# The first weight pieces are asked for when three rows of x have landed, in place of seven

### What is the reference?

```python
mod_ctx = (jax.nn.silu(c_ctx) @ w_ada[l] + b_ada[l])[None, :]
mod_lat = jax.nn.silu(c) @ w_ada[l] + b_ada[l]
...
sh1, sc1, g1, sh2, sc2, g2 = jnp.split(mod[:, None, :].astype(x.dtype), 6, axis=-1)
h = rmsnorm(x, p['norm1_g']) * (1.0 + sc1) + sh1
mix, new_states = mixer(h, states, p, pos)      # begins with proj = h @ p['w_in']
x = x + g1 * mix
h = rmsnorm(x, p['norm2_g']) * (1.0 + sc2) + sh2
x = x + g2 * conv_ffn(h, p)
```

### Which lines change?

The semaphore of the first rows of x now covers rows 0 to 2 in place of rows 0 to 6, and GpSimd waits for it before it asks for the pieces. The other rows count on the second semaphore. ScalarE waits for both, thus for all eight rows, as before. No instruction and no byte is added or taken away.

```diff
@@ sp_program
             for kc in range(8):
-                e.dma_start(out=xT[:, kc, 0:1024], in_=xT_d[kc * 128:(kc + 1) * 128, 0:1024]).then_inc(*tick(f"ld_x0{kc // 7}", kc, by=16))
+                e.dma_start(out=xT[:, kc, 0:1024], in_=xT_d[kc * 128:(kc + 1) * 128, 0:1024]).then_inc(*tick(f"ld_x0{int(kc > 2)}", kc, by=16))
@@ act_first
-                    q.wait_ge(*at("ld_x00", 6))
+                    q.wait_ge(*at("ld_x00", 2))
                     q.wait_ge(*at("ld_x01", 7))
```

### Where does the old version spend its time?

The page is one execution under the profiler, slowest core; times in us unless marked ns, Lnnn a source line. Parts: engine busy times, 40 slices in busy tenths (PEclk is TensorE's granted clock), DMA queues, the critical chain, the costliest instruction groups (busy, mean ns, idle before and its releaser), DMA issues.

```text
span 1687.8 us, 31204 instructions; the slowest of 8 cores (1662.2 to 1687.8 us)
## 1 busy us (share of the span) xinstructions
PE 1382.9 (82%) x10820; PEld 955.1 (57%) x10866; DVE 1113.4 (66%) x1718; ACT 972.0 (58%) x1646; POOL 461.1 (27%) x511
## 2 busy tenths in 40 slices
PE   2587856789999987689998774578999997978997
PEld 0344544468886554448744443355888754544873
DVE  3686578568886256448768648875788734664864
ACT  4465766575666366336655676565666554653662
POOL 2251015303433202214433301340334320041440
PEclk9788977899999989799999998699999999979998
DMA  9741246673424621889763113648223353128965
GB/s 219 120 101 38 48 71 126 103 121 51 69 43 74 114 39 24 147 142 174 132 106 71 35 29 75 129 86 150 50 52 61 58 92 67 27 56 132 174 124 182
DMA packets 37305, 156.60 MB, mean 93 GB/s; under 512 B 5792, under 2 KB 9120, under 8 KB 27424
## 3 DMA queue, kind: packets, MB, share of 16 engines
q0 software_dynamic: 23184, 130.65, 45.5%
q1 hardware_dynamic: 12960, 23.23, 4.1%
q10 hardware_dynamic: 1008, 0.73, 0.2%
HBM read 271.84 MB, written 13.39 MB: 169 GB/s over the span
## 4 chain that ended last, share of the span: by engine, by line
PE 62%; DVE 12%; ACT 10%; issue 9%; DMA 5%; POOL 1%; DVEq 0%; SPq 0%; ACTq 0%; another core or an unknown queue 0%; POOLq 0%
PE psd L1255 28%; PE psd L664 11%; DMA wbuf<-wpk 4%; PE psd L1222 4%; PE psd L864 3%; DVE cacc L1981 2%; PE psd L821 2%; ACT Sbf L1440 1%; PE psd L874 1%; PE psd L714 1%; DMA xT<-xT 1%; DVE xT L2208 1%; DVE Am L1872 1%; DVE xc L1956 1%; PE psd L978 1%
## 5 line engine op out<-in xcount | busy, mean ns | idle before, releaser
L1255 PE MATMUL psd<-h2T,wbuf 128*128 128x258 bf16 x4224 | 474.4, 274 | 8.3 <-DVE h2T L1941 8.3
L1255 PEld LDWEIGHTS psd<-h2T,wbuf 128*128 128x128 bf16 x4224 | 411.6, 98 | 71.4 <-issue 9.9
L1736 ACT ACTIVATE uacc<-psd,pk 128x512 f32<-128x512 f32 x264 | 205.1, 777 | 181.4 <-PE psd L1255 181.0
L2402 POOL TENSOR_TENSOR actT<-uacc,uacc 128x512 bf16<-128x512 f32 x132 | 167.7, 1271 | 311.1 <-ACT uacc L1726 306.2
L664 PE MATMUL psd<-actT,wbuf 128*128 128x512 bf16 x1031 | 234.8, 385 | 7.0 <-DVE xT L2208 3.2
L544 POOL DMA_DIRECT2D wbuf<-wpk x156 | 86.2, 555 | 543.3 <-PE psd L1222 86.8
L2284 DVE SCALAR_TENSOR_TENSOR uacc<-psd,pk,uacc 128x512 f32<-128x512 f32 x264 | 198.1, 750 | 53.3 <-ACT uacc L1736 39.7
L2286 DVE SCALAR_TENSOR_TENSOR uacc<-psd,pk,uacc 128x512 f32<-128x512 f32 x264 | 198.2, 751 | 28.9 <-DVE uacc L2284 1.8
L2208 DVE SCALAR_TENSOR_TENSOR xT<-psd,modT,xT 128x512 f32<-128x512 f32 (+1 forms) x112 | 74.6, 670 | 171.1 <-PE psd L664 119.9
L664 PEld LDWEIGHTS psd<-actT,wbuf 128*128 128x128 bf16 x1056 | 104.2, 99 | 130.2 <-issue 14.0
L1981 DVE SCALAR_TENSOR_TENSOR cacc<-psd,pk,cacc 128x512 f32<-128x512 f32 x126 | 92.9, 748 | 16.3 <-ACT cacc L1519 6.7
(11 more groups left out here) (274 smaller groups left out, 2202.5 us busy)
## 6 DMA issues: line engine op xcount, KB each, us to landing
wbuf<-wpk POOLq DMA_DIRECT2D x76, 1024.0 KB, 14.4
wbuf<-wpk POOLq DMA_DIRECT2D x32, 704.0 KB, 8.9
wbuf<-wpk POOLq DMA_DIRECT2D x24, 768.0 KB, 8.9
yT<-yo SPq DMA_DIRECT2D x24, 256.0 KB, 2.1
o_ssd<-Sst SPq DMA_DIRECT2D x12, 384.0 KB, 4.4
xT<-xT SPq DMA_DIRECT2D x8, 512.0 KB, 11.8
wbuf<-wpk POOLq DMA_DIRECT2D x8, 512.0 KB, 8.2
wbuf<-wpk POOLq DMA_DIRECT2D x16, 256.0 KB, 8.0
```

The costliest lines, as they stand in the source:

```text
L1255: ins = e.matmul(out=pair(pd[u % 4])[:, s2, 0:258], lhsT=wv[:, kc, j * 128:(j + 1) * 128], rhs=B.h2T[:, kc, 2 * p + s2, :], start=(kc == 0 ...
L1736: e.activation(out=ua[:], in_=pair(pd[u % 4])[:, :, 1:257], func=AF.Identity, scale=pk[:, l, wc:wc + 1], bias=pk[:, l, wb:wb + 1]).then_in ...
L2402: e.tensor_tensor(out=B.actT[:, fc, p * 512:(p + 1) * 512].rearrange("p (a b) -> p a b", a=2), in0=B.uacc[(2 * i + 1) % 8][:], in1=B.uacc[ ...
```

### How fast was the old version?

| | |
|---|---|
| time, median of 3 runs | 1687.67 us (1681.66 to 1792.29) |
| time of the profiled execution | 1689.34 us |
| its span (slowest core, core 6) | 1687.8 us |
| spans of the 8 cores | 1662.2 to 1687.8 us |
| PE busy | 1382.9 us (82%) |
| DVE busy | 1113.4 us (66%) |
| ACT busy | 972.0 us (58%) |
| POOL busy | 461.1 us (27%) |
| HBM read, written | 271.84 MB, 13.39 MB |

### Faster or slower?

New time over old: 1.0027, so close to no change.

The changed kernel took 1692.61 us (median of 12 runs, 1688.17 to 1866.42) beside 1686.32 us for the kernel before (12 runs). The ratio is 1.0027, with a 95% interval of 1.0016 to 1.0039: 4.6 us slower (0.0027 of 1686.32 us; 2.7 to 6.6 us by the interval). Both medians contain some disturbed executions, which the ratio leaves out. So the change is within 2%, but it is a small loss clear of the noise, where a small gain was forecast.

The account below looks back on a forecast made before the run. The prediction took the fully busy DMA engines to bound the kernel ahead of TensorE's first projection. Its terms, 0 for v, 0 to -2 us for hT and 0 to +2 us for late x, gave about -1 of 1687.67: 1686 us, range 1679 to 1693.

Parts of the forecast that it names:

- GpSimd can ask for the pieces 6 to 7 us earlier: GpSimd's issue of the weight pieces at 20.77 us: the third row of x lands 6 to 7 us before it.
- The DMA engines are full, so the v piece lands no earlier: Ahead of TensorE's v projection at 58.27 us: same bytes, no idle DMA time, so its weights still land near 58 us.
- x lands 7 to 12 us later: Weight pieces and x share the engines, so the squares, begun at 22.15 us, begin some 7 to 12 us later.
- ScalarE's 11.19 us of idle time absorb that: ScalarE, idle 11.19 us before the first hT activation at 48.72 us, has room for the later squares.
- 0 for v: Term for the weights of TensorE's v projection: they still land near 58 us, a change of 0.
- 0 to -2 us for hT: Term for the twelve last hT activations, 8.57 us: an earlier modulation could let them end up to 2 us sooner.
- 0 to +2 us for late x: Term for the later landing of x on the shared DMA engines: a cost of 0 to +2 us.
- the 25.3 us that the small S0 load needed: Sign from the small S load, 25.3 us while pieces streamed: a load sharing the engines with them gets the smaller part.
- The strongest way to the other side: x lands 15 us late, 4 us more than ScalarE's idle time; hT ends 4 us later, kernel takes 1691 us.
- The range, 1679 to 1693 us, and within 2%: Whole kernel: 1686 us predicted; chance 0.98 within 2%, 0.01 faster and 0.01 slower by over 2%.

### Why was the prediction wrong?

**The main cause of the loss is the late position table ctab, not the late x.** The loads that SyncE asks for, x and then ctab, share the DMA engines with the weight pieces once GpSimd asks for these. With the wait on three rows, ctab landed at 43.2 us in place of 24.6 us. VectorE builds the decay tables from it, in its program ahead of the norm's products (tmpx), so these began at 53.2 us in place of 34.1 us, and the first hT activation at 57.4 in place of 48.9 us. With x nearly as late (squares, the first use of x, at 32.8 us; 34.0 in the changed kernel and 22.5 before) but nobody waiting for ctab in layer 0, which leaves the positions out of its decays, hT began at 49.9 us and the kernel took 1.0000 times the time before (0.9985 to 1.0015), where the changed kernel took 1.0027 (1.0016 to 1.0039). Each ratio is against the kernel before on the same chip.

Point by point:

- *GpSimd can ask for the pieces 6 to 7 us earlier.* It did so 8.2 us earlier.
- *The DMA engines are full, so the v piece lands no earlier.* Nearly right. The engines were full, but what landed ahead of the v piece was not the same: S0, the last load of SyncE's queue, landed near 34 us before and near 61 us after. With nobody waiting for ctab, v's first matmul began at 56.2 us, 1.6 us earlier than before (57.8). In the changed kernel nothing of this was won: v began at 58.4 us and waited for hT, no longer for a weight piece.
- *x lands 7 to 12 us later.* Right: 11.6 us.
- *ScalarE's 11.19 us of idle time absorb that.* Right for x to within 0.5 us. With the tables out of the way there are 17.2 us from the squares to the first hT activation and 4.5 us more to the last twelve. Before, these twelve began at 55.3 us, so the squares may begin up to 33.6 us, 11.1 us later than they did, before the twelve slip. With the squares 20.0 us later (ctab asked for ahead of row 3 of x) GpSimd's clear of Sbf, which waits for the last hT, slipped by 8.9 us, just what is over 11.1 us; with the squares 10.3 us later and nobody waiting for ctab it came 0.8 us earlier.
- *Sum: 0 for v, 0 to -2 us for hT, 0 to +2 us for late x.* This is the step that failed: the sum has no term for what stood in the queue behind x. (Its two ranges are also centred on 0 us; the step from there to -1 us has no working.) The prediction took the 25.3 us that the small S0 load needed as a sign of how little a load gets beside the weight pieces, but S0 stands behind x, ctab and the ropes in its queue, and ctab was delayed in the same way. The prediction followed the weights and x, and took the idle time of ScalarE for the whole reserve. ctab slipped by 18.6 us, more than x in front of it, and the reserve that it used was VectorE's: before, VectorE's first tmpx was ready at 34.1 us for an hT that could begin at 48.9 us. A slip of 19.1 us is over those 14.8 us by 4.3 us. The rest of the 8.6 us comes from VectorE's order: the work between tmpx and the modulation no longer hid behind the wait for the pieces, and took 4.2 us from 53.2 to 57.4 us. Some 2 us of the slip of the first tmpx are a clash of VectorE with a clear of GpSimd, shown in the last section.
- *The strongest way to the other side: x lands 15 us late and the kernel takes 1691 us.* The time was about right and the route was not taken. x landed 11.6 us late, and with x 10.3 us late and ctab out of the way there was no loss. The mechanism itself is real: with the squares 20.0 us late the kernel took 1.0070 times the time before.
- *The range, 1679 to 1693 us, and within 2%.* The time lay inside, but the direction was wrong: -1 us forecast, +4.6 us measured (2.7 to 6.6).

Four more kernels bear on it. With ctab alone late (39.8 us, x as before) the kernel took 1.0024 times the time before (1.0008 to 1.0040), though hT and Sbf slipped by only 3.1 and 1.2 us; the rest of that loss is open. With ctab asked for ahead of row 3 of x, x landed 8.4 us later still than in the changed kernel, and the kernel took 1.0070 (1.0042 to 1.0097). With ctab through ScalarE's queue it was used at 28.1 us, hT began at 53.0 us although x was 1.8 us later than in the changed kernel, and the ratio was 1.0012 (0.9994 to 1.0030). With a wait for five rows, ctab was used at 32.2 us, 7.6 us late, and the ratio was 1.0006 (0.9989 to 1.0024): a slip that still fits in VectorE's reserve costs nothing.

How the engines are shared shows in the queues' rows. In the stretch from 17 to 33 us of the changed kernel, on core 1, with packets, MB landed and share of the 16 engines:

```profile
q0 software_dynamic: 252, 1.93, 72.3%
q1 hardware_dynamic: 309, 1.18, 25.5%
```

and of the kernel before, same core and stretch, where the pieces were asked for only at 21.25 us:

```profile
q0 software_dynamic: 182, 1.36, 54.7%
q1 hardware_dynamic: 801, 2.17, 41.7%
```

In the changed kernel GpSimd's queue (q0) and SyncE's (q1) put through packets in like number, but those of the weight pieces are twice as large as they land (7.7 KB on the average beside 3.8 KB) and are read as F32, twice that again, and take longer, so SyncE's loads get a quarter of the engines' time. The Trainium skill, "DMA: Bandwidth & Descriptors", section "Queues, rings and completion order", says that each engine goes round the queues that have work, one packet at a time. The like numbers, 252 and 309, agree with that.

### What carries over to other kernels?

- Before an early issue is moved earlier, list what stands behind the loads that it will share the engines with. With the DMA engines full, what is brought forward pushes other loads back, and what stands further back in the queue was pushed further: x by 11.6 us, ctab behind it by 18.6 us, and S0 at its end needed 52.2 us to land in place of 25.3 us.
- The reserve of a late load is that of the engine which uses it first, in the order of that engine's program. Look at who waits in line behind the first use, not only at the idle time of the engine that is next on the chain.
- Putting the late load ahead in the same queue handed the delay to its neighbour (1.0070). A queue of its own left no loss that can be told from none (1.0012, 0.9994 to 1.0030), nor did a later start of the big stream, with five rows of x (1.0006, 0.9989 to 1.0024). None of the kernels was measurably faster than the one before.

### What did the runs show of the hardware?

VectorE's table instructions and GpSimd's clear of Vp got in each other's way. In the changed kernel, core 1, both began at 42.87 us:

```profile
42.87 2.66 POOL L2430 MEMSET Vp<- 128x3072 f32 x1 [26.17 <-PE psd L649]
42.87 2.87 DVE L1797 TENSOR_SCALAR rmask<-ctab,retla 128x384 f32<-128x384 f32 x1 [28.99 <-DMA ctab<-ctab]
```

The same VectorE instruction takes 0.41 us elsewhere in this trace, so it stood still for about 2.5 us, nearly the length of the clear. Not every VectorE instruction did. On core 7 of the same run the clear began at 46.31 us; the scalar_tensor_tensor inside it took its usual 0.62 us, and only the tensor_scalar behind it stood still:

```profile
46.31 2.73 POOL L2430 MEMSET Vp<- 128x3072 f32 x1 [31.41 <-PE psd L649]
46.55 0.62 DVE L1799 SCALAR_TENSOR_TENSOR rmask<-ctab,retla,rmask 128x384 f32<-128x384 f32 x1
47.08 2.17 DVE L1797 TENSOR_SCALAR rmask<-ctab,retla 128x384 f32<-128x384 f32 x1
```

In the kernel before the clear met a later table step (six ssdDI instructions in 3.44 us on core 6, 1.06 us in the changed kernel) and cost nothing, since VectorE had time. In the changed kernel it lay on the chain to hT: from ctab to the first hT it took 14.2 us (57.4 less 43.2), and 12.1 us (51.9 less 39.8) where ctab alone was late and the clear was over. The Trainium skill, "SBUF — State Buffer", section "Who interferes with whom", says that VectorE in a two-port mode and GpSimd hold a shared pair of ports for a whole instruction while the other is fully blocked. The trace agrees on the block: one instruction of 2.87 us beside a clear of 2.66 us. In which mode VectorE ran, no run here shows.
